# A split, two store waits and a first piece moved across stage borders in a hybrid decoder step

### Which function is being tuned?

```python
h = rms(x) * (1 + scale1(c)) + shift1(c)
proj = h @ w_in                       # RWKV columns | NSA columns (1304) | two merge gates
q, kc, vc, ks, vs, kw, vw, gates = split(NSA columns)   # q, ks, kw normalised per head
ck, cv = compress(kc), compress(vc)   # with cached pages
...                                   # attention, RWKV, merge, x = x + ga1 * (merged @ w_o)
h2 = rms(x) * (1 + scale2(c)) + shift2(c)
val, gate = split(h2 @ w_up)
conv = b + sum(ext[:, i:i + t] * w[i] for i in range(3))   # ext: gate rows with the state ahead
y = (silu(conv) * val) @ w_down       # x + ga2 * y is the output; ext[:, t:] is the new state
```

### What does the change do?

In `norm_in` the third tile is split too, into the half of the piece buffer that the first tile held, once the product of the first tile is done; two half products of the second tile's second column group become one behind the last turn. `project_nsa` then starts its splits at the fourth tile. The loads of stored rows for `compress` are issued ahead of the last tile's copies and norms, and the waits for stores go from the end of `project_nsa` to the end of the queue's list in `compress`; the buffers that the stores read now live through both stages. The wait for the convolution state's store goes from `ffn_up` to the end of `ffn_down`. The first piece of `ffn_down` is split block by block, and TensorE waits for each block.

```diff
@@ norm_in, scalar
-                    nc.scalar.activation(HP[0][:, i, :, :], S["hT"][:, :, 128 * i:128 * i + 128], ACT.Copy).then_inc(S["h_hi"], 1)
+                    nc.scalar.activation(HP[0][:, i % 2, :, :], S["hT"][:, :, 128 * i:128 * i + 128], ACT.Copy).then_inc(S["h_hi"], 1)
...
                 norm(8)
+                act.wait_ge(mm_done, 1)
+                h_high(2)
@@ norm_in, vector (h_low uses i % 2 likewise)
                     if i == 3:
                         h_low(1)
+                    if i == 7:
+                        h_low(2)
@@ norm_in, tensor
                 product(1, [0], range(4, 8))
-                product(1, [1], range(0, 4))
                 turn(8)
-                product(1, [1], range(4, 8))
+                product(1, [1], range(0, 8))
@@ project_nsa
-        P = sb("Pn", [128, 2, 1280])
+        P = S["Pn"]
...
-        rows, gate_rows = sb("mod_rows2", [128, 512]), sb("gate_rows", [9, 512])
+        rows, gate_rows = sb("mod_rows2", [128, 512]), S["gate_rows"]
@@ project_nsa, sync
                     if i == 8:
                         sp.wait_ge(mm_done, 9)
                         sp.dma_start(S["cw1"][0][:, :, :], A["cw1_k"]).then_inc(S["cmp_k"], 16)
-                    sp.wait_ge(copied, 4 * (i + 1))
-                    sp.wait_ge(normed, i + 1)
-                    if i == 8:
                         for q in range(2):
                             sp.wait_ge(out_done[q], 16 * sum(n_out(i) for i in range(q, 8, 2)))
                         for kind in range(2):
...
                                 sp.dma_start(dst.rearrange("m (r d) -> m r d", d=HD),
                                              src[:, :, 64 * g:64 * g + 64]).then_inc(S[f"cmp_xp{kind}"], 16)
+                    sp.wait_ge(copied, 4 * (i + 1))
+                    sp.wait_ge(normed, i + 1)
                     for (op, os), c in outs:
...
                 gate_store(7)
-                for q in range(2):
-                    sp.wait_ge(out_done[q], 16 * sum(n_out(i) for i in range(q, 9, 2)))
-                sp.wait_ge(win_copy, 32)
-                sp.wait_ge(gate_out, 64)
+                S["nsa_out"] = [(out_done[q], 16 * sum(n_out(i) for i in range(q, 9, 2))) for q in range(2)]
+                S["nsa_copies"], S["gates_out"] = win_copy, gate_out
@@ project_nsa, scalar (h_part) and vector (h_rest)
-                    if 2 <= i + 1 < 9:
+                    if 3 <= i + 1 < 9:
@@ compress, sync
                 pages(sp, 0)
+                sp.wait_ge(*S["nsa_out"][0])
+                sp.wait_ge(*S["nsa_out"][1])
+                sp.wait_ge(S["nsa_copies"], 32)
+                sp.wait_ge(S["gates_out"], 64)
@@ ffn_up
                 sp.dma_start(S["conv_dram"], ext[:, :, :]).then_inc(S["conv_out"], 16)
-                sp.wait_ge(S["conv_out"], 16)
@@ ffn_down, sync
                 store_rows(NQ - 1)
+                sp.wait_ge(S["conv_out"], 16)
@@ ffn_down, scalar
-                for m in range(NPC + 2):
+                for f in range(4):
+                    nc.scalar.activation(AR[0][:, 0, f, :], aT[:, f, 0:PIECE], ACT.Copy).then_inc(first_hi if f < 3 else hi_done, 1)
+                for m in range(1, NPC + 2):
@@ ffn_down, tensor
-                    pe.wait_ge(lo_done, m + 1)
+                    if m:
+                        pe.wait_ge(lo_done, m + 1)
                     for half in range(2):
                         for f in range(b - a):
+                            if m == 0:
+                                pe.wait_ge(*((first_lo, f + 1) if f < 3 else (lo_done, 1)))
@@ ffn_down, vector
-                for m, (n, i) in enumerate(pieces):
+                for f in range(4):
+                    dve.wait_ge(*((first_hi, f + 1) if f < 3 else (hi_done, 1)))
+                    nc.vector.tensor_tensor(AR[1][:, 0, f, :], aT[:, f, 0:PIECE], AR[0][:, 0, f, :].bitcast(F32),
+                                            ALU.subtract).then_inc(first_lo if f < 3 else lo_done, 1)
+                for m, (n, i) in enumerate(pieces[1:], 1):
```

More of the change, by code:

```diff
@@ L357, in h_low @@
                     dve.wait_ge(S["h_hi"], i + 1)
-                    nc.vector.tensor_tensor(HP[1][:, i, :, :], S["hT"][:, :, 128 * i:128 * i + 128], HP[0][:, i, :, :].bitcast(F32),
+                    nc.vector.tensor_tensor(HP[1][:, i % 2, :, :], S["hT"][:, :, 128 * i:128 * i + 128], HP[0][:, i % 2, :, :].bitcast(F32),
                                             ALU.subtract).then_inc(S["h_lo"], 1)
@@ L3038, in ffn_up @@
         prev = sb("conv_prev", [128, FC, 16])
-        ext = sb("conv_last", [128, FC, 18])
+        ext = S["conv_last"]
         pP = S["up_banks"][:, :, :].rearrange("p (n i) c -> p n i c", i=3)
@@ L3148, in ffn_down @@
         x_in = [sem(f"fd_x{k}") for k in range(2)]
-        gate_in, hi_done, lo_done, mm, evicted, turned, gated, added = (
-            sem(f"fd_{n}") for n in ("gate_in", "hi", "lo", "mm", "evicted", "turned", "gated", "added"))
+        first_hi, first_lo, gate_in, hi_done, lo_done, mm, evicted, turned, gated, added = (
+            sem(f"fd_{n}") for n in ("first_hi", "first_lo", "gate_in", "hi", "lo", "mm", "evicted", "turned", "gated", "added"))
         turn_after, waiting = {}, []
@@ L3332, in step_kernel @@
                     S["cw1"] = [sb("cw1_k", [128, 16, 128], pages)]
+                    S["Pn"] = sb("Pn", [128, 2, 1280], pages)
+                    S["gate_rows"] = sb("gate_rows", [9, 512], pages)
                     for n in ("cmp_k", "cmp_pe", "cmp_xp0", "cmp_xp1"):
@@ L3362, in step_kernel @@
             aT = sb("aT", [128, FC, T], ffn)
+            S["conv_last"] = sb("conv_last", [128, FC, 18], ffn)
             with parts:
```

### What does the profiler show before the change?

How to read it: one execution, slowest core, us unless ns; L and a number is a source line. 1 busy time by engine, 2 the same in 40 slices (tenths; PEclk the granted TensorE clock), 3 DMA queues, 4 the chain that set the end, 5 groups by cost and what they waited for, 6 DMA issues and landing times. The chain is left out here.

```text
span 2669.0 us, 46891 instructions
## 1 busy us (share of the span) xinstructions
PE 2434.6 (91%) x19623; PEld 2052.9 (77%) x19623; DVE 1193.2 (45%) x2283; ACT 768.2 (29%) x1405; POOL 467.3 (18%) x348
## 2 busy tenths in 40 slices
PE   6897998999857899898989899999999999989998
PEld 4676884454424686766768899987999999989998
DVE  5432225555513352635345544447433333335665
ACT  4232225566411222213122433322111111113332
POOL 4001210000120000000000233350333322323332
PEclk8997898999868999999899899999999999989999
DMA  7435421101342000000000111133211111122221
GB/s 277 181 138 150 136 64 45 33 1 48 110 128 73 24 3 21 11 14 18 14 1 17 39 48 48 48 112 98 61 48 42 46 48 48 48 74 59 77 76 45
DMA packets 157972, 171.66 MB, mean 64 GB/s; under 512 B 14617, under 2 KB 143962, under 8 KB 155522
## 3 DMA queue, kind: packets, MB, share of 16 engines
q1 hardware_dynamic: 152130, 152.93, 18.3%
q0 software_dynamic: 5632, 15.74, 2.0%
HBM read 155.74 MB, written 17.05 MB: 65 GB/s over the span
## 5 line engine op out<-in xcount | busy, mean ns | idle before, releaser
L165 POOL CAST w_hi<-w_raw 128x1024 fp32r<-128x1024 f32 x102 | 108.5, 1063 | 1466.5 <-DMA w_raw<-in_w_in 677.7
L173 PE MATMUL pP_u<-h_hi,w_hi 128*128 128x352 f32 x1056 | 340.9, 323 | 0.3 <-PEq L2832 0.3
L174 PE MATMUL pP_u<-h_lo,w_hi 128*128 128x352 f32 x1056 | 338.5, 321 | 0.0
L175 PE MATMUL pP_u<-h_hi,w_lo 128*128 128x352 f32 x1056 | 338.4, 320 | 0.0
L167 POOL TENSOR_TENSOR w_lo<-w_raw,w_hi 128x1024 fp32r<-128x1024 f32 x102 | 243.6, 2388 | 8.2
L173 PEld LDWEIGHTS pP_u<-h_hi,w_hi 128*128 128x128 f32 x1056 | 198.1, 188 | 0.7 <-issue 0.6
L174 PEld LDWEIGHTS pP_u<-h_lo,w_hi 128*128 128x128 f32 x1056 | 198.5, 188 | 0.0
L175 PEld LDWEIGHTS pP_u<-h_hi,w_lo 128*128 128x128 f32 x1056 | 197.9, 187 | 0.0
L1792 PE MATMUL pB_e<-hT,w_rwkv 128*128 128x352 f32 x576 | 182.3, 473 | 16.8 <-DVE rw_slots L1816 9.5
L3121 DVE TENSOR_TENSOR conv<-conv,conv_sig 128x1056 f32<-128x1056 f32 x22 | 50.2, 2281 | 312.7 <-ACT conv_sig L3089 312.7
L173 PE MATMUL pP_d<-a_piece_hi,w_hi 128*128 128x352 f32 x528 | 173.8, 329 | 14.5 <-DVE a_piece_lo L3278 14.3
(11 more groups left out here) (498 smaller groups left out, 4865.3 us busy)
## 6 DMA issues: line engine op xcount, KB each, us to landing
w_raw<-in_w_up SPq DMA_DIRECT2D x44, 512.0 KB, 4.2
ybT<-in_w_ada SPq DMA_DIRECT2D x9, 2048.0 KB, 7.7
kv_ring<-in_pool_kv SPq DMA_DIRECT2D x80, 128.0 KB, 2.2
w_raw<-in_w_down SPq DMA_DIRECT2D x20, 512.0 KB, 3.4
cx<-in_pool_c POOLq DMA_DIRECT2D x64, 128.0 KB, 3.0
cx<-in_pool_c SPq DMA_DIRECT2D x64, 128.0 KB, 2.9
w_raw<-in_w_in SPq DMA_DIRECT2D x16, 512.0 KB, 4.2
w_rwkv<-in_w_in SPq DMA_DIRECT2D x14, 512.0 KB, 4.2
```

Source lines behind the costliest of these rows:

```text
L165: engine.tensor_copy(hi, source).then_inc(done, 1)
L173: nc.tensor.matmul(out, w_hi, x_hi, start=start, stop=False)
L174: nc.tensor.matmul(out, w_hi, x_lo, start=False, stop=False)
L175: return nc.tensor.matmul(out, w_lo, x_hi, start=False, stop=stop)
```

### How fast was the old version?

| what | value |
|---|---|
| median of three runs | 2676.2 us (2674.34 to 2678.79) |
| the profiled execution's own time | 2670.7 us |
| its span | 2669.0 us |
| mean granted TensorE clock | 0.945 |
| TensorE matmul busy | 2434.6 us (91%) |
| VectorE busy / ScalarE busy / GpSimd busy | 1193.2 / 768.2 / 467.3 us |
| high part of a down piece, ScalarE (L3214) | 1284 ns mean |
| low part of a down piece, VectorE (L3278) | 1942 ns mean |

### Faster or slower?

Run time stayed within half a per cent, down by 0.34%.

| what | before | after |
|---|---|---|
| median | 2675.88 us (7 runs, 2673.57 to 2678.79) | 2667.26 us (7 runs, 2659.44 to 2671.73) |
| ratio, 95% interval | | 0.9966 (0.9953 to 0.9979) |
| profiled execution / its span | 2670.7 / 2669.0 us | 2667.26 / 2665.6 us |
| mean granted clock | 0.945 | 0.947 |

The kernel is 8.6 us faster by the medians, against a forecast of 13 us; the interval of the ratio stands for 5.6 to 12.6 us.

The account below looks back on a forecast made before the run. TensorE was taken to bound the three places changed, so idle time removed there comes off the end. 4 + 6 + 5 = 15 us, less 2 us, gave 2663 us, range 2657 to 2669.

Parts of the forecast that it names:

- the projection's start: Third tile's split moved into the norm stage: up to 8 us freed, 4 expected, the rest becoming a wait for a load.
- the down projection: Conv store to first matmul: 1.8 us from not awaiting the store, about 3.5 from a quarter-sized first piece, together 5.
- losses: 2 us taken off the sum for slow-clock stretches that stay and deferred stores competing with page loads.
- The projection's end: Next stage starts 6 us earlier: loads moved ahead give 3.6 us, not awaiting the landing of stores about 2.4.
- The load that the prediction names: At the projection's start: the w_ada block, loaded in 7.3 to 13.2 us from about 82 us on.
- the way to slower: Compression stage: deferred stores delay pages and weights, half-clock pauses add; gives back 15 us and 7 more, 2683 us; slower 0.03.

### Why the prediction came near for the sum and not for two of its three terms

The change makes the kernel 8.6 us faster (2675.88 to 2667.26 us, ratio 0.9966, 0.9953 to 0.9979). The main cause is the border between projection and compression: with the loads issued ahead and the store waits deferred there, and nothing else changed, the kernel took 2666.96 us, ratio 0.9967 (0.9954 to 0.9980), as much as the whole within the intervals. The forecast was 2663 us, range 2657 to 2669, from 4 us at the projection's start, 6 at its end and 5 in the down projection, less 2 for losses. The measured time lies in that range although one of the three terms was worth nothing.

**The projection's end: right.** The forecast was that loads ahead of the last stores and the landing of those stores hold up the next stage by 6 us. TensorE's pause there went from 9.96 to 3.50 us, so 6.5 us came off, and 6 were forecast. Of these 6.5 us, 3.6 are the loads that went ahead of the first store, and 2.8 lie between that store and the next stage (7.16 us before, 4.32 after), where 2.4 were forecast. The compression stage lost none of it: the attention scores began 168.1 us behind its start with and without the deferred stores.

**The projection's start: the step that failed.** The forecast was that of 8 us freed by splitting the third tile into its high and low parts in the stage before, 4 would stay and the rest would become a wait for a block of weights. The direction of that caution was right, but nothing stayed. With the split alone the kernel took 2674.65 us against 2676.63, ratio 0.9995 (0.9987 to 1.0004). The wait for the low half, 5.78 us, went; the wait for the second 2 MB block of the modulation weights `w_ada` grew from 2.6 us to 11.1 with the split alone and 10.7 in the whole change, and the stretch at a granted clock of 0.50 moved behind it. The load that the prediction names, from about 82 us on, is that of the first block, and the wait for it cost 0.29 us in the changed kernel; what it missed is what stands ahead of the second one: two copies of 2 MB from HBM to HBM, issued at the stage's start on the same queue. In all seven kernels with these copies at the start, the product with the second block began 33.9 to 34.3 us behind the stage's start, though the block was asked for between 12.5 and 21.3 us behind it. With the copies issued later the product began at 22.9 us without a wait, and the kernel took 2653.56 us, 13.7 us less than with the whole change. So the queue set the time, and the wait for the low half was slack that the copies' end would have cost anyway. The packet records show why the issue did not matter: in the changed kernel 64 of the block's 128 packets started only when the copies ran out, and the product began 5.3 us behind the copies' last packet in the kernel before and in the changed one.

While TensorE waited, the DMA engines were not full: their mean share was 0.48 from 105 to 110 us and 0.38 from 110 to 115. The Trainium skill, in "DMA: Bandwidth & Descriptors", section "Why a DMA increments its semaphore by 16 and not by 1", says that the number of engines a transfer uses is the largest number up to 16 that divides the slowest dimension of both sides; these copies have 8 samples there, which makes 8 of the 16. The trace agrees: its packet records have eight packets of the copies in flight at nearly every moment, and half of the block behind them. Which eight engines these are no run here shows.

**The down projection: mis-sized.** The forecast was 5 us, from a store (that of the convolution state) no longer awaited and from a first piece whose high and low parts are made block by block. The first matmul did come 5.15 us earlier (2.40 us behind the store, where it had been 7.55). But the end of the first piece, with that part alone, came only 2.7 us earlier (10.79 us behind the store for 13.45), and the time fell by 3.5 us (ratio 0.9987, 0.9975 to 0.9998). What did not hold is the step that each quarter of the piece needs a quarter of the time: VectorE's low part of the second block took 2.68 us, because GpSimd's subtraction of 2.52 us ran at that moment, and TensorE stood for 1.3 us at the half clock. With GpSimd's split behind the first piece all four took 0.52 us, the pause went, and the end of the first piece came at 8.09 us, 5.4 us earlier than before. The forecast's sum did not follow from its own figures either: three quarters of the 1.28 us on ScalarE and 1.9 on VectorE are 2.4 us and not about 3.5. Those figures are means over all pieces; the first low part took 3.61 us in the kernel before, beside a subtraction of GpSimd, and with it some 3.7 us come out. So the collision could be read there before anything was changed. The Trainium skill, in "SBUF — State Buffer", section "SBUF: two separate sides", describes one pair of ports that VectorE and GpSimd hold by turns for a whole instruction. The trace agrees: 2.68 us beside GpSimd, 0.52 us without it; the slow one began 0.2 us behind the start of GpSimd's subtraction and ended 0.4 us behind its end.

**The sum and the way to slower.** With 0, 6.5 and 3.5 us the terms give 10 us, and 8.6 us were measured. The two parts measured alone, the border and the down projection, gave 8.8 and 3.5 us; the whole's interval of 5.6 to 12.6 us holds their sum, so whether anything is lost between them stays open. The 2 us taken off for losses were near what the down projection gave back, but less than the 4 us that the projection's start fell short of its term. That the deferred stores would hold up the loads of cached pages in the compression stage and turn the change slower did not happen.

### What carries over to other kernels?

Before a wait is taken away, look up the next thing that the freed engine will ask for, and what stands ahead of that thing on its queue: a load whose landing does not move with its issue takes every gain ahead of it. Bulk copies that nobody needs soon belong behind the loads that someone waits for, and waits for stores at the end of a stage belong ahead of the place where their buffers are next reused or what they stored is next read. When a first piece is cut small, check which engine its parts collide with, since here one instruction of a neighbour took back half of the cut: the piece ended 2.7 us earlier beside it and 5.4 us earlier without it.

### What did the runs show of the hardware that was not expected?

- A 2 MB load behind two HBM-to-HBM copies of 2 MB landed in 13.2 us when it was issued 20.7 us behind the stage's start and in 21.3 us when issued at 12.6 us, with the engines' mean share at 0.48 and below towards the end; with the copies issued later, one by one, no such load took over 10.5 us. In the case of 21.3 us half of the load's packets started beside the copies, and the other half only as the copies ended.
- A subtraction of VectorE over 352 columns took 0.52 us alone and 2.68 us beside a subtraction of GpSimd. It goes both ways: GpSimd's subtraction took 2.36 us where it had started first, and 3.65 us where it started 0.65 us behind one of VectorE.
- After the pause of 10.73 us the granted clock was 0.50, and sixteen matmuls that take 1.92 us at full clock took 3.64 us; so a wait that is moved takes its slow stretch with it.
